# Moving the exponentials and products of a head's first half from its predecessor's attention into the projections

### What does this kernel compute?

```python
q, v, zf, zb, g = split(h @ w_in)            # projections
f = lb + (1 - lb) * sigmoid(z); k = 1 - f    # forget gates of both directions
b = cumsum(log f) within a chunk             # the "scans"
o = tril(q exp(b) @ (k exp(-b)).T) @ v + (q exp(b)) @ S
S = exp(b_last) * S + (k exp(b_last - b)).T @ v
y = rms(o_f + o_b) * norm_g * silu(g) @ w_out
```

### Which lines change?

The exponentials of unit A of `hp` are issued on ScalarE after block 3 of the projections, ahead of the evictions of block 4. `dve_QK` is split in `dve_Q` and `dve_K`; those of unit A are issued on VectorE inside the state loop, between the updates of `m` = 7 and `m` = 8. The logarithm of unit B is issued right after the projections, the scans of unit B one attention block earlier, and the exponentials of unit B ahead of the squares of block 2. On TensorE the sums of squares of blocks 0 and 1 are issued ahead of the next output block, and that of block 4 after the first projection of the next step.

```diff
 # pe_heads, in the projections
                             pe_proj(e, hp, bi, i)
+                        if bi == 0 and i == 0 and ha > 0:
+                            pe_ss(e, ha - 1, 4)
...
-                pe_ss(e, ha, 4)
+            pe_ss(e, NH - 1, 4)
 # pe_attn_block
+            if 0 < b < 3 and h < NH - 1:
+                pe_ss(e, h, b - 1)
             pe_out_block(e, h, b)
-            if b > 0:
+            if b >= 3 or b > 0 and h == NH - 1:
                 pe_ss(e, h, b - 1)
 # act_heads
                     if bi == 1 and 0 < hp < NH:
                         act_ln(e, hp, 0)
+                    if bi == 3 and 0 < hp < NH:
+                        act_exp(e, hp, 0)
...
                 if hp < NH:
-                    act_exp(e, hp, 0)
+                    act_ln(e, hp, 1)
                 act_sq(e, ha, 0)
-                if hp < NH:
-                    act_ln(e, hp, 1)
                 for b in range(5):
...
                     act_rstd(e, ha, b)
-                    if b < 4:
-                        act_sq(e, ha, b + 1)
                     if b == 1 and hp < NH:
                         act_exp(e, hp, 1)
                         act_rates(e, hp)
+                    if b < 4:
+                        act_sq(e, ha, b + 1)
 # dve_states
                 if m == 3 and h + 1 < NH:
                     dve_scan(e, h + 1, 0)
+                if m == 7 and h + 1 < NH:
+                    dve_Q(e, h + 1, 0)
+                    dve_K(e, h + 1, 0)
 # dve_heads, attention
                     elif b == 1:
-                        dve_QK(e, hp, 0)
-                    elif b == 2:
                         dve_scan(e, hp, 1)
...
                 dve_readout(e, ha, 3)
                 if hp < NH:
-                    dve_QK(e, hp, 1)
+                    dve_Q(e, hp, 1)
+                    dve_K(e, hp, 1)
                 dve_readout(e, ha, 4)
```

More of the change, by code:

```diff
@@ L1388, in dve_scan, with dve_Q @@
                                  op0=ALU.add, op1=ALU.mult).then_inc(v_scan, 1)
-        def dve_QK(e, h, u):
+        def dve_Q(e, h, u):
             c0, n = TU[u]
             ts = slice(c0 * 128, (c0 + n) * 128)
-            halves = [qs[:, ts], QQ[h % 2][:, 0, ts], QQ[h % 2][:, 1, ts], KK[h % 2][:, 0, ts], KK[h % 2][:, 1, ts]]
-            q4, Q0, Q1, K0, K1 = [v.rearrange("p (c g j) -> p g c j", g=2, j=64) for v in halves]
-            e1, s4, e2 = [b[u].rearrange("p (g c j) -> p g c j", g=4, j=64) for b in (lu, su, du)]
+            q4, Q0, Q1 = [v.rearrange("p (c g j) -> p g c j", g=2, j=64) for v in (qs[:, ts], QQ[h % 2][:, 0, ts], QQ[h % 2][:, 1, ts])]
+            e1 = lu[u].rearrange("p (g c j) -> p g c j", g=4, j=64)
             e.wait_ge(a_E, 8 * h + 4 * u + 2)
@@ L1401, in dve_QK, with dve_K @@
                                        op0=ALU.mult, op1=ALU.mult).then_inc(v_Q, 1)
+        def dve_K(e, h, u):
+            c0, n = TU[u]
+            ts = slice(c0 * 128, (c0 + n) * 128)
+            K0, K1 = [KK[h % 2][:, d, ts].rearrange("p (c g j) -> p g c j", g=2, j=64) for d in range(2)]
+            s4, e2 = [b[u].rearrange("p (g c j) -> p g c j", g=4, j=64) for b in (su, du)]
             e.wait_ge(a_E, 8 * h + 4 * u + 4)
@@ L1425, in dve_heads @@
                         dve_v(e, g, u)
-                    dve_QK(e, hp, 0)
-                    dve_QK(e, hp, 1)
+                    for u in range(2):
+                        dve_Q(e, hp, u)
+                        dve_K(e, hp, u)
                     continue
```

### What does the profiler show before the change?

How to read it: one execution, slowest core, us unless ns; L and a number is a source line. 1 busy time by engine, 2 the same in 40 slices (tenths; PEclk the granted TensorE clock), 3 DMA queues, 4 the chain that set the end, 5 groups by cost and what they waited for, 6 DMA issues and landing times.

```text
span 2232.4 us, 34526 instructions; the slowest of 8 cores (2220.8 to 2232.4 us)
## 1 busy us (share of the span) xinstructions
PE 1708.8 (77%) x10496; PEld 900.4 (40%) x10496; DVE 1506.4 (67%) x1812; ACT 1335.6 (60%) x1686; POOL 471.7 (21%) x850
## 2 busy tenths in 40 slices
PE   3768877888779887798876679967778787865777
PEld 1345445544555455554554334423323232321233
DVE  2735667657666676666766436637899999997744
ACT  2735565565565665656556223338999999997311
POOL 1012212332122211323112300001222323132300
PEclk9789989999899998999988579978888898987889
DMA  9212131221312112111112246520313132213255
GB/s 196 80 29 39 31 59 30 41 54 36 59 26 44 21 30 40 27 24 23 29 31 39 40 107 204 177 30 10 47 29 48 20 47 39 38 29 76 76 168 180
DMA packets 119394, 131.20 MB, mean 59 GB/s; under 512 B 97808, under 2 KB 97936, under 8 KB 115114
## 3 DMA queue, kind: packets, MB, share of 16 engines
q0 software_dynamic: 40192, 54.53, 15.5%
q1 hardware_dynamic: 75952, 66.08, 10.7%
q10 hardware_dynamic: 3072, 8.39, 1.2%
HBM read 151.63 MB, written 31.88 MB: 82 GB/s over the span
## 4 chain that ended last, share of the span: by engine, by line
PE 49%; issue 17%; DVE 15%; ACT 12%; DMA 3%; POOLq 2%; POOL 2%; DVEq 1%; ACTq 0%; SPq 0%
PE ps L670 22%; PE ps L579 5%; PE ps L685 3%; PE ps L847 2%; DVE arena L1499 2%; DMA arena<-o 2%; PE ps L871 2%; ACT arena L1147 2%; PE ps L596 2%; DVE arena L1400 2%; DVE arena L1404 2%; PE ps L857 2%; POOLq L382 1%; ACT arena L1183 1%; ACT arena L1180 1%
## 5 line engine op out<-in xcount | busy, mean ns | idle before, releaser
L670 PE MATMUL ps<-arena 128*128 128x512 bf16 (+1 forms) x2560 | 549.1, 370 | 0.2
L670 PEld LDWEIGHTS ps<-arena 128*128 128x128 bf16 x2560 | 250.3, 100 | 247.3 <-issue 43.5
L446 POOL TENSOR_SCALAR arena<-arena,small 128x128 bf16<-128x128 f32 x544 | 233.2, 449 | 381.8 <-DVE arena L1349 223.2
L1353 DVE SCALAR_TENSOR_TENSOR arena<-arena,small,ps 128x128 f32<-128x128 f32 x512 | 145.2, 342 | 138.8 <-PE ps L718 117.8
L871 PE MATMUL ps<-arena 128*128 128x512 bf16 (+1 forms) x640 | 176.7, 397 | 73.1 <-ACT arena L1147 59.9
L847 PE MATMUL ps<-arena 128*128 128x512 bf16 (+1 forms) x640 | 154.6, 409 | 65.3 <-DVE arena L1466 63.9
L1147 ACT ACTIVATE arena<-ps,rgvh 128x512 f32<-128x512 f32 (+1 forms) x320 | 180.4, 654 | 12.8 <-PE ps L871 9.2
L685 PE MATMUL ps<-arena 128*128 128x256 bf16 x1152 | 154.4, 293 | 20.0 <-DVE arena L1363 20.0
L479 POOL TENSOR_TENSOR arena<-arena 128x2048 f32<-128x2048 f32 x16 | 74.6, 4663 | 420.4 <-DVE arena L1484 420.4
L1020 ACT ACTIVATE arena<-ps 128x512 f32<-128x512 f32 (+1 forms) x160 | 87.0, 555 | 126.9 <-PE ps L670 126.3
L1461 DVE SCALAR_TENSOR_TENSOR arena<-ps,rgv,arena 128x2047 f32<-128x2047 f32 (+1 forms) x48 | 112.2, 2337 | 46.8 <-ACT arena L1123 46.8
(11 more groups left out here) (166 smaller groups left out, 3286.8 us busy)
## 6 DMA issues: line engine op xcount, KB each, us to landing
arena<-hgw POOLq DMA_DIRECT2D x16, 1024.0 KB, 8.9
arena<-adaw POOLq DMA_DIRECT2D x12, 1024.0 KB, 9.2
arena<-x SPq DMA_DIRECT2D x4, 2048.0 KB, 36.7
arena<-rgw POOLq DMA_DIRECT2D x32, 256.0 KB, 6.7
arena<-x SPq DMA_DIRECT2D x16, 512.0 KB, 6.1
x<-arena SPq DMA_DIRECT2D x16, 512.0 KB, 3.3
arena<-x SPq DMA_DIRECT2D x64, 128.0 KB, 2.9
out<-arena ACTq DMA_DIRECT2D x64, 128.0 KB, 3.0
```

The source lines that it names most:

```text
L446: e.tensor_scalar(out=Sbf[di][:, n, :], in0=Tst[di][(j - 1) % 4], scalar1=RV[d][:, n:n + 1], scalar2=1.0, op0=ALU.mult, op1=ALU.mult).then ...
L670: mm = e.matmul(proj_bank(h, k)[:, 0:sz], lhsT=wq[:, kc, i * 128:(i + 1) * 128], rhs=hT0[:, kc, s0:s0 + sz], start=(kc == 0), stop=(kc == 7))
L1353: e.scalar_tensor_tensor(out=t, in0=Tst[di][(j - 1) % 4], scalar=RV[d][:, n:n + 1], in1=src, op0=ALU.mult, op1=ALU.add).then_inc(v_T, 1)
```

### How long did it take before?

| | before |
|---|---|
| median of 3 runs (range) | 2230.46 us (2230.22 to 2232.59) |
| profiled execution, its time / span | 2234.09 us / 2232.4 us |
| busy: TensorE matmul (PE) | 1708.8 us, 77% of the span |
| busy: VectorE (DVE) | 1506.4 us, 67% |
| busy: ScalarE (ACT) | 1335.6 us, 60% |
| busy: GpSimd (POOL) | 471.7 us, 21% |
| chain that ended last, by engine | PE 49%, issue 17%, DVE 15%, ACT 12% |
| granted TensorE clock, mean of each core | 0.87 to 0.876 |

### What was expected?

TensorE, hardly idle in the projections, was taken to lose its time in attention, waiting for masks and squares. Per step 8.5 - 4.5 - 1 = 3 us, over 15 steps at most 45, taken as 40: 2190 us, range 2170 to 2218.

### What happened to the run time?

New time over old: 1.010, so slower.

The changed kernel takes 2250.15 us at its fastest, with a ratio to the kernel before of 1.010 (95% interval 1.0077 to 1.0122): about 22 us slower, where 40 us faster had been forecast. The later runs were made on two chips on which many executions, of the kernel before too, were slowed on one die at a lower granted clock; the experiments are therefore compared by the length of a step inside one profiled execution, as the median of the eight cores.

The account below looks back on a forecast made before the run.

Parts of the forecast that it names:

- the sum that gave the forecast: Per step with a next head: 8.5 us back, less 4.5 and 1 us, leaving about 3 us in each of 15.
- the attention would start 4 to 5 us later: Projections' end: early loads and exponentials on ScalarE cost 3 us, 4 to 5 us where products hold VectorE.
- 8.5 us would come back in attention: Attention, per step: up to 8.5 us, from one mask wait of 3.1 us and most of 5.4 us for squares.
- only 0.5 to 1.5 us would be lost at the next transposes: Next step's start: TensorE comes earlier to the transposed keys, unit B's products not yet done; 0.5 to 1.5 us lost.
- the forecast gain of 3 us: Net per step in the 15 steps with a next head: about 3 us, 45 us at most, 40 us taken.
- The table loads: ScalarE, between the copy of block 3 and the evictions of block 4: a load of 1.28 us, exponentials, a load back.
- The rival that I named: Attention: start delayed 5.2 us, squares still wait, only 3.1 us returns; 2 us lost a step, 2260 us; slower given 0.11.

### Why was the prediction wrong?

Head 6 stands here for the steps of heads 0 to 7, which also compute a piece of a later modulation between the projections; head 12 stands for the later steps, which do not.

**The main cause.** The exponentials of unit A, issued on ScalarE ahead of the evictions of block 4, hold the last copy of the transposed keys, which TensorE needs before the attention can start. TensorE's wait for that copy rose from 8.6 to 64.5 us over 14 steps, up to 5.8 us at a time. With the rest of the new order in place and the products of unit A left in attention, moving these exponentials early lengthened a step from 67.22 to 71.69 us; the whole change took 72.15 us a step and the kernel before 69.97 us. In the projections ScalarE was no idle engine at this point: its next piece of work there ended a wait of TensorE. This cost was in the sum that gave the forecast; two other terms of that sum failed.

**That the attention would start 4 to 5 us later was right.** The first mask came 4.6 us (head 6) and 4.8 us (head 12) later behind the head's first state update than in the kernel before. The sum took 4.5 us.

**That 8.5 us would come back in attention was too much; this is one step that failed.** It was to be 5.4 us of waits for squares and one wait of 3.1 us for masks. The squares went as forecast: the exponentials of unit B began 15.1 us behind the first mask instead of 20.2 us, and the waits fell from 5.2 to 0.6 us in a later step. The masks did not. Their waits fell from 5.3 to 3.4 us in a step with modulation work and from 3.9 to 3.4 us in a later one, since the scans of unit B, four of about 1.5 us, now stand in front of the same masks as the products did: the shorter of the two waits went, and the one of 3.1 us became 3.4 us. Attention, from its first mask to the next projections, became 7.0 us shorter in the step of head 6 (31.8 to 24.9 us) and 4.9 us in that of head 12 (30.0 to 25.1 us). I had read the waits from one step with modulation work and applied them to all 15.

**That only 0.5 to 1.5 us would be lost at the next transposes was the other.** In a later step TensorE waited 3.2 us there. Counted from the first mask, it was through with attention 4.9 us earlier, but VectorE ended the key products of unit B, for which the transposes wait, only 0.9 us earlier. With these keys multiplied ahead of the queries the wait vanished, and the step took 68.21 instead of 72.15 us, less than in the kernel before.

In the step of head 12 the terms as measured give +4.8 - 4.9 + 3.1 = 3.0 us (the last by the distance from the first projection to the first transposes, 8.1 us before and 11.2 after), and the step grew from 68.4 to 71.4 us. Of the 6 us between this and the forecast gain of 3 us, 3.6 us are the attention, 2.1 us the transposes and 0.3 us the later start.

**The clock was not in the sum at all.** From the first mask to the next projections of head 12 the granted clock fell from 0.87 to 0.78, as a mix of its two levels, 1.2 and 2.4 GHz, and TensorE was busy 0.8 us longer. Behind the wait of 5.7 us the first product of values took 3.55 us, and 1.92 us behind the wait of 1.04 us in the kernel before. The Trainium skill, "TensorE: Matmul & The Clock Gate", Part 1, says that the clock follows how busy the array has been; this case agrees, in that the slow products stand behind the long waits. Sixteen matmuls put into the wait, their results unused, gave back 1.5 us in each of the later steps, which the change had lengthened by 2.5 us, and nothing in the steps with modulation work. So the clock is a part of the loss; how large it is in all was not measured.

**The table loads were sized right.** Each took 1.28 us, as in the kernel before. The Trainium skill, "ScalarE: Activation LUTs", section "What ACT_TABLE_LOAD costs", has about 1283 ns for the load, with which the trace agrees, and about 1380 ns of draining for each switch, which it does not show: the first exponential starts 1.31 us behind the end of the copy (1070.82 to 1072.13 us). With the exponentials shortened to 64 of their 1024 columns, the rest left out, and the loads kept, the attention started only 0.8 us earlier, because the products on VectorE then held the last state update. Loads without exponentials were not tried with the products out of the way, so what the added pair of loads costs by itself stays open.

**The rival that I named** (products delay the start by all of their 5.2 us, squares still wait, 2260 us) came near in time and not in its reason: the squares no longer waited, and with the exponentials early the products' early place is worth 0.5 us a step.

### What carries over to other kernels?

Before work is moved into a stage where an engine looks half idle, find what that engine does next in its program and who waits for it: here 6.7 us of table loads and exponentials were put in front of a copy for which TensorE then waited 5.7 us, and 2.75 us a step of gain became 2.18 us of loss. When one part of a change makes an engine arrive earlier, price the next thing that it will wait for by its producer's own end; the order of the query and key products there was worth 3.9 us a step. A bundle of reorderings is best split: the half that was only a new order in attention ran at 2203.85 us beside 2248.35 us of the kernel before on the same chip. That half with the keys first as well was not run.

### What was not expected of the hardware?

Sixteen matmuls that kept TensorE busy for 3.62 us of its wait for the last copy of the keys, with 2.26 us of it left idle, did not make the next product of values fast (3.27 us against 3.55 us without them), but one 17 us later took 2.12 us instead of 3.59: where the low clock fell moved with what had run before. The attention started no earlier, and the later steps still became 1.5 us shorter.
